# Constants behind kv_3's slabs, q_0 ahead of the norm, rows transposed in two stacks: a fused decoder layer on eight cores

## The chip, the cores and the metric

The kernel runs on the 8 cores of one Trainium2 chip, as one program with its own data on each core. The cores don't talk to each other; they share the memory of their die. The metric is the time of one execution on the device in microseconds, that of the slowest core. The profile is of one execution, and core 4 is the slowest in it, so the rows are core 4's where no other core is named.

Each core has TensorE (PE: matrix products; "PEld" is its loading of the stationary operand), VectorE (DVE), ScalarE (ACT), GpSimd (POOL) and a sync engine (SP) that here issues nearly all DMA transfers, in order. A product's result goes to PSUM. The engines run their own instruction lists and meet at semaphores.

## The reference

One decoder layer is applied to a prompt of 1024 tokens and to 8 single sample tokens, all in f32, with D = 1024:

```python
h = rmsnorm(x, g_pre_mix)
proj = h @ w_in                      # pool channels | q k v o | gates i, f | memory queries | 3 branch gates
# branch A: causal means over 2, 4, 8, 16 tokens, minus the token, times w_pool
# branch B: mLSTM with 4 heads of 256
#   b = cumsum(log_sigmoid(f)); running maximum m; weights exp(b_t - b_s + i_s - m_t)
# branch C: attention of 4 heads to 256 memory tokens, kv = rmsnorm(mem, g_mem) @ w_mem_kv
merged = sum(gate_b * (branch_b @ w_br_b))
x = x + rmsnorm(merged @ w_out, g_post_mix)
f = jnp.square(jax.nn.relu(rmsnorm(x, g_pre_mlp) @ w_ff1)) @ w_ff2
x = x + rmsnorm(f, g_post_mlp)
```

`rmsnorm(x, g)` is x over the root of the mean of its squares over D, times g.

## The kernel before

Each core computes 128 prompt tokens (16 of each block of 128) and one sample token: N = 130 columns with one of padding. The weights come as **slabs** of 128 x 1024 f32 (512 KB, two of them for a pair of 128 output features) from one stream, through a ring of 9 buffers, `slab_raw`. Slab n can be loaded once TensorE has finished with slab n - 9. There are 178 slabs, and the work on them is cut into **units** that `unit_order` lists; every engine walks the same list and does its own part of each unit. So the list sets the order of all queues. It begins

kv_0, no, q_0, kv_1, nm, q_1, kv_2, nh, kv_3, q_2, q_3, xq_0, xq_1, g_0, vt, ...

- **kv_i** (slabs 0 and 1; 4 and 5; 8 and 9; 10 and 11 for i = 0 to 3): keys and values of the memory tokens. They are computed in split precision: ScalarE writes the high part of a slab (`slab_hi`), VectorE the rest (`slab_lo`), and TensorE makes products of both. `split_range` says how far ahead in the list an engine splits slabs. The splits of a unit come at the head of VectorE's and ScalarE's part of an earlier one: those of kv_3 stand at the head of q_1.
- **no, nm, nh**: sums of squares over the features for the norms of x, of the memory and of the halo (the tokens in front of each run of 16), as products with a matrix of ones. Then ScalarE takes the root, and VectorE the reciprocal (`r_own`, `mem_r`, `halo_r`). For nm and nh VectorE first adds the eight blocks of squares down to two (`add_squares`); no takes all eight.
- **q_i, xq_i, g_i, o_i**: projections of two slabs, 16 products of 130 columns. q_0 and q_1 use `x_g` (x times its gain) and are scaled afterwards with `r_own`; the others use `hn`, which VectorE makes from `x_g` and `r_own`.
- **gv**: the core's own 128 value features and 10 gate features. GpSimd copies `gate_w` from it and scales it to `gv_g`.
- **tr, ac, bc**: the mLSTM's gates. tr turns them into rows of 1024 tokens on 5 partitions; ScalarE copies `row_f`; VectorE scans it to `row_b` (sum), makes `row_a`, scans `row_m` (maximum) and makes `row_w` = `row_a` less the last of `row_m`. ac turns the four rows back into columns by blocks of 128 tokens, VectorE copies those to `a_col` and spreads them, and bc broadcasts them by products. In the list they stand as g_3, tr, g_4, g_5, dg, ac, g_6, bc, g_7; ac first does seven products of g_6 (`put_ahead`), and bc seven of g_7.

PSUM has four slots of two banks, which the units take in turn: unit u waits until the result of unit u - 4 has been taken.

The sync queue loads the first slabs with the memory and x, then slabs 2 to 8 and the halo, and then slab by slab, with the constants ahead of kv_3's first slab (number 10).

Of the kernel before, what the change touches and what calls it, by code (L numbers as in the profile page):

```python
# [11 lines left out]
P = 128  # L12
# [34 lines left out]
def unit_order():  # L47
    units = [("kv", 0), ("no",), ("q", 0), ("kv", 1), ("nm",), ("q", 1), ("kv", 2), ("nh",), ("kv", 3), ("q", 2), ("q", 3)]
# [117 lines left out]
def parts(s):  # L166
# [43 lines left out]
    ("row_a", [5, T], F32, DECAY, DECAY), ("row_f", [5, T], F32, DECAY, DECAY), ("row_b", [5, T], F32, DECAY, DECAY),  # L210
    ("row_m", [5, T], F32, DECAY, DECAY), ("row_w", [5, T], F32, DECAY, DECAY), ("tok_m", [P, BLOCKS, 4], F32, DECAY, DECAY),
# [49 lines left out]
def hybrid_layer(nc, d):  # L261
    with ExitStack() as ctx:
# [9 lines left out]
        def sem(name):  # L272
            return ctx.enter_context(nc.semaphore(name))
# [31 lines left out]
        s_x_sq = sem("x_squared")  # L305
        s_halo_sq = sem("halo_squared")
# [6 lines left out]
        s_row_w = sem("row_w_ready")  # L313
        s_yx_dec = sem("yx_of_the_sample")
# [111 lines left out]
        def _(sp):  # L426
# [60 lines left out]
        def _(pool):  # L487
# [16 lines left out]
            pool.tensor_tensor(b["gain2"][:, :], b["vec"][:, V_POST:V_POST + KD], b["vec"][:, V_MLP:V_MLP + KD], ALU.mult).then_inc(s_gain, 1)  # L504
            for u, name in enumerate(UNITS):
# [11 lines left out]
                elif name == ("k", 0, 0, 0):  # L517
# [3 lines left out]
                    pool.tensor_copy(b["key_hl"][:, :, :, 0:GV], b["gv_hl"][:, :, :, :].bitcast(F32)).then_inc(s_gv_copy, 1)  # L521
                elif name == ("bc",):
# [92 lines left out]
        def _(pe):  # L615
# [63 lines left out]
            for u, name in enumerate(UNITS):  # L679
# [5 lines left out]
                if kind == "no":  # L685
                    for k in range(KD):
                        pe.wait_ge(s_x_sq, k // 4 + 1)
                        last = pe.matmul(bank(u, 0)[:, 0:N], b["ones"][:, :], b["sq_own"][:, k, :], start=k == 0, stop=k == KD - 1)
# [119 lines left out]
                elif kind == "ac":  # L808
# [359 lines left out]
        def _(dve):  # L1168
# [147 lines left out]

            for u, name in enumerate(UNITS):
                kind = name[0]
                if kind == "no":
                    splits(split_range(done[0], u, LOW_AHEAD))  # L1320
                    dve.wait_ge(*summed(name))
                    step(dve.reciprocal(b["r_own"][:, :], b["std_own"][:, :]))
                    continue
# [13 lines left out]
                if kind == "q" and i < 2:  # L1337
# [233 lines left out]
                if name == ("q", 0):  # L1571
                    add_squares(b["mem_sq"], (s_mem_sq, 2), s_mem_sum)
                    for e in range(2):
                        q = slice(4 * e, 4 * e + 4)
                        dve.tensor_tensor(b["hn"][:, q, :], b["x_g"][:, q, :], b["r_own"][:, :].unsqueeze(1).to_broadcast([P, 4, N]), ALU.mult)\
                           .then_inc(s_hn_row, 1)
                    dve.wait_ge(s_hn_row, 2)
                    dve.tensor_copy(b["hnd"][:, :, :], b["hn"][:, :, OWN:N]).then_inc(s_hnd, 1)
                elif name == ("q", 1):
# [169 lines left out]
```

## Time and profile before

| | us |
|---|---|
| runs: median of 3 (lowest, highest) | 436.85 (433.87, 457.73) |
| the profiled execution's own time | 436.61 |
| its span on the slowest core (core 4) | 434.7 |
| TensorE busy, core 4 | 421.3 |
| VectorE, ScalarE, GpSimd busy | 180.3, 116.4, 55.4 |
| granted TensorE clock, mean | 0.988 |
| DMA | 102.94 MB, 237 GB/s |
| gv has landed and GpSimd begins on it, core 4 | 31.62 |

The span is the time from the first to the last instruction on a core; the execution's time is 1.9 us longer. A granted clock of 1.00 is 2.4 GHz and one of 0.50 is 1.2 GHz. A granted clock below 1.00 stood behind nh on cores 1, 3, 4, 5 and 7. The cores one by one, with the longest wait of TensorE after its start (ahead of nh in each) and the start of q_2 behind kv_3:

| core | span | wait ahead of nh | q_2 starts |
|---|---|---|---|
| 0 | 431.4 | 1.20 | 45.90 |
| 1 | 431.6 | 2.39 | 47.84 |
| 2 | 429.5 | 3.44 | 47.06 |
| 3 | 431.6 | 2.42 | 49.13 |
| 4 | 434.7 | 3.68 | 51.96 |
| 5 | 432.8 | 3.66 | 50.39 |
| 6 | 429.1 | 1.58 | 46.74 |
| 7 | 431.2 | 2.19 | 48.72 |

### The profile page before, as it was taken

Reading aid. Unit: us, or ns where it says so; the run is one execution under the profiler, and the core shown is the slowest. Engines: PE = TensorE matmul, PEld = TensorE weight load, DVE = VectorE, ACT = ScalarE, POOL = GpSimd, SP = SyncE. Lnnn points to the kernel's source line nnn. Section 1 sums busy time; section 2 is a strip of 40 time slices with the busy share of each in tenths; the row PEclk is TensorE's granted clock in tenths of the full one; section 3 lists DMA queues with packets and bytes.
Section 4 is the critical chain, followed back from the end, with each engine's and each line's share of the span. In section 5 each row is a group of like instructions: output and inputs, shape, how many; then the busy total and the mean of one; then the engine's idle time right before and its main releaser. Section 6 shows DMA issues by size and latency. Waiting matters only on the chain.

```text
span 434.7 us, 9215 instructions; the slowest of 8 cores (429.1 to 434.7 us)
## 1 busy us (share of the span) xinstructions
PE 421.3 (97%) x3420; PEld 411.6 (95%) x3420; DVE 180.3 (41%) x382; ACT 116.4 (27%) x241; POOL 55.4 (13%) x76
## 2 busy tenths in 40 slices
PE   8996999999999999999999999999999999999993
PEld 8895899999999999999999999999999999999992
DVE  1687477768975265853306223313422222000003
ACT  2845103358244413875213200002300000000010
POOL 0002002010000005360003000360250000000010
PEclk9999799999999999999999999999999999999998
DMA  7999689771389577996225998898989999999941
GB/s 161 339 318 329 227 247 296 227 208 63 105 240 284 152 240 206 178 313 233 96 98 155 294 293 230 264 286 262 286 279 294 296 281 297 289 295 291 291 180 49
DMA packets 30726, 102.94 MB, mean 237 GB/s; under 512 B 5724, under 2 KB 5980, under 8 KB 30300
## 3 DMA queue, kind: packets, MB, share of 16 engines
q1 hardware_dynamic: 30252, 101.29, 76.4%
q10 hardware_dynamic: 432, 1.07, 0.8%
q8 instruction: 29, 0.48, 0.5%
q14 instruction: 13, 0.11, 0.1%
HBM read 99.51 MB, written 2.83 MB: 235 GB/s over the span
## 4 chain that ended last, share of the span: by engine, by line
PE 89%; DMA 5%; SPq 3%; DVE 1%; issue 1%; ACT 1%; DVEq 0%; ACTq 0%
PE psum L635 45%; PE psum L930 13%; DMA slab_raw<-w_stream 5%; PE psum L854 3%; PE psum L762 3%; PE psum L856 3%; PE psum L855 3%; PE psum L793 3%; PE psum L794 3%; PE psum L795 3%; PE psum L625 2%; SPq L454 1%; PE psum L658 1%; PE psum L626 1%; SPq L438 1%
## 5 line engine op out<-in xcount | busy, mean ns | idle before, releaser
L635 PE MATMUL psum<-hn,slab_raw 128*128 128x130 f32 x640 | 73.4, 275 | 0.0
L635 PEld LDWEIGHTS psum<-hn,slab_raw 128*128 128x128 f32 x640 | 72.5, 190 | 0.6 <-issue 0.5
L635 PE MATMUL psum<-x_g,slab_raw 128*128 128x130 f32 x576 | 65.2, 275 | 0.0
L635 PEld LDWEIGHTS psum<-x_g,slab_raw 128*128 128x128 f32 x576 | 64.8, 190 | 0.1
L930 PE MATMUL psum<-f,slab_raw 128*128 128x130 f32 x512 | 57.5, 274 | 0.0
L930 PEld LDWEIGHTS psum<-f,slab_raw 128*128 128x128 f32 x512 | 57.4, 190 | 0.0
L1182 DVE TENSOR_TENSOR slab_lo<-slab_raw,slab_hi 128x1024 fp32r<-128x1024 f32 (+1 forms) x26 | 29.5, 1144 | 19.5 <-ACT slab_hi L953 8.4
L854 PE MATMUL psum<-score_hi,slab_hi 128*128 128x450 f32 (+7 forms) x88 | 29.0, 330 | 0.0
L855 PE MATMUL psum<-score_lo,slab_hi 128*128 128x450 f32 (+7 forms) x88 | 27.9, 317 | 0.0
L856 PE MATMUL psum<-score_hi,slab_lo 128*128 128x450 f32 (+7 forms) x88 | 27.8, 318 | 0.0
L793 PE MATMUL psum<-key_hl,slab_hi 128*128 128x256 f32 (+6 forms) x88 | 27.1, 308 | 0.0
L794 PE MATMUL psum<-key_hl,slab_hi 128*128 128x256 f32 (+6 forms) x88 | 27.1, 308 | 0.0
L795 PE MATMUL psum<-key_hl,slab_lo 128*128 128x256 f32 (+6 forms) x88 | 27.0, 307 | 0.0
L956 ACT ACTIVATE slab_hi<-slab_raw 128x1024 fp32r<-128x1024 f32 x22 | 23.2, 1057 | 14.2 <-DMA slab_raw<-w_stream 14.2
L625 PE MATMUL psum<-mem_hl,slab_hi 128*128 128x512 f32 x64 | 25.3, 429 | 0.3 <-DVE slab_lo L1182 0.3
L1237 DVE COPY f_t<-psum 128x260 f32<-128x260 f32 x16 | 6.9, 429 | 39.8 <-PE psum L635 39.8
L626 PE MATMUL psum<-mem_hl,slab_lo 128*128 128x256 f32 x64 | 19.0, 296 | 0.0
L1237 DVE COPY w_f<-psum 128x260 f32<-128x260 f32 x3 | 1.3, 428 | 41.1 <-PE psum L930 41.1
L1002 ACT ACTIVATE w_sq<-w_f 128x260 f32<-128x260 f32 x3 | 1.3, 419 | 62.6 <-DVE w_f L1237 62.6
L854 PEld LDWEIGHTS psum<-score_hi,slab_hi 128*128 128x128 f32 x88 | 16.7, 190 | 0.6
L855 PEld LDWEIGHTS psum<-score_lo,slab_hi 128*128 128x128 f32 x88 | 16.8, 190 | 0.5
L856 PEld LDWEIGHTS psum<-score_hi,slab_lo 128*128 128x128 f32 x88 | 16.7, 189 | 0.5
(315 smaller groups left out, 637.9 us busy)
## 6 DMA issues: line engine op xcount, KB each, us to landing
slab_raw<-w_stream SPq DMA_DIRECT2D x176, 512.0 KB, 5.7
mem<-mem SPq DMA_DIRECT2D x2, 512.0 KB, 10.0
o_kv<-kv_t SPq DMA_DIRECT2D x1, 1024.0 KB
state_t<-state_t SPq DMA_DIRECT2D x1, 1024.0 KB, 7.5
slab_raw<-w_own SPq DMA_DIRECT2D x2, 512.0 KB, 5.2
o_C_s<-state_t SPq DMA_DIRECT2D x1, 1024.0 KB
gv_raw<-gv SPq DMA_DIRECT2D x1, 552.0 KB, 14.0
x_own<-x_own SPq DMA_DIRECT2D x2, 260.0 KB, 10.9
```

The lines of the kernel that those rows point to most:

```text
L625: pe.matmul(out[:, 0:2 * width], hi(n, c), moving, start=first, stop=False)
L626: return pe.matmul(out[:, 0:width], lo(n, c), moving[:, 0, :], start=False, stop=last)
L635: last = pe.matmul(bank(u, e)[:, 0:width], b["slab_raw"][:, n % RING, P * c:P * c + P], moving(k), start=k == 0, stop=k == blocks - 1)
L793: pe.matmul(out, hi(n, k), key_hi, start=first, stop=False)
L794: pe.matmul(out, hi(n, k), key_lo, start=False, stop=False)
L795: last = pe.matmul(out, lo(n, k), key_hi, start=False, stop=end)
L854: pe.matmul(out, hi(n, s), b["score_hi"][:, cols], start=s == 0, stop=False)
L855: pe.matmul(out, hi(n, s), b["score_lo"][:, cols], start=False, stop=False)
L856: last = pe.matmul(out, lo(n, s), b["score_hi"][:, cols], start=False, stop=end)
L930: last = pe.matmul(bank(u, e)[:, 0:N], b["slab_raw"][:, m % RING, P * k:P * k + P], b["f"][:, KD * c + k, :], start=c == 0 and k == 0, sto ...
L956: act.activation(b["slab_hi"][:, i % HI_RING, :], b["slab_raw"][:, n % RING, :], ACT.Copy).then_inc(s_hi, 1)
L1182: dve.tensor_tensor(out, full, high.bitcast(F32), ALU.subtract).then_inc(sem_, 1)
```

## The change

It has three parts, which don't need each other.

1. **Sync queue.** gv and the eight constants are loaded ahead of the first slab of q_3 (number 14), behind slabs 10 to 13, instead of ahead of slab 10.
2. **Order of the first norm.** In the list q_0 stands ahead of no. GpSimd adds the second four blocks of x's squares to the first four, and no makes 4 products. VectorE's taking of q_0 (`first_q`: q_f, hn and hnd) moves to no, since it needs `r_own`. The additions of the memory's squares come at q_0's place and those of the halo's at the end of nm.
3. **Rows in two stacks.** `row_b` and `row_m` share a tile of 37 partitions (0 to 4 and 32 to 36), `row_a` and `row_w` another. GpSimd clears both once tr is done, and VectorE's first scan waits for that. ac makes 16 transposes of [37 x 128] instead of 32 of [5 x 128], into both banks of its slot; VectorE takes them in two copies, and first copies the last of `row_m` to `m_last`.

```diff
-    units = [("kv", 0), ("no",), ("q", 0), ("kv", 1), ("nm",), ("q", 1), ("kv", 2), ("nh",), ("kv", 3), ("q", 2), ("q", 3)]
+    units = [("kv", 0), ("q", 0), ("no",), ("kv", 1), ("nm",), ("q", 1), ("kv", 2), ("nh",), ("kv", 3), ("q", 2), ("q", 3)]
...
-                if first and name == ("kv", 3):
+                if first and name == ("q", 3):
                     sp.dma_start(b["gv_raw"][:, :, :], d["gv"]).then_inc(s_own, 16)
...
+            pool.wait_ge(s_x_sq, 2)
+            pool.tensor_tensor(b["sq_own"][:, 0:4, :], b["sq_own"][:, 0:4, :], b["sq_own"][:, 4:8, :], ALU.add).then_inc(s_x_sum, 1)
...
+                elif name == ("tr",):
+                    pool.wait_ge(*pe_done(name))
+                    for rows in ("rows_aw", "rows_bm"):
+                        pool.memset(whole(b[rows]), 0.0).then_inc(s_rows_clear, 1)
...
-                    for k in range(KD):
-                        pe.wait_ge(s_x_sq, k // 4 + 1)
-                        last = pe.matmul(bank(u, 0)[:, 0:N], b["ones"][:, :], b["sq_own"][:, k, :], start=k == 0, stop=k == KD - 1)
+                    pe.wait_ge(s_x_sum, 1)
+                    for k in range(4):
+                        last = pe.matmul(bank(u, 0)[:, 0:N], b["ones"][:, :], b["sq_own"][:, k, :], start=k == 0, stop=k == 3)
...
-                    for e, row in ((3, "row_b"), (0, "row_a"), (2, "row_m"), (1, "row_w")):
-                        of_queries = row in ("row_b", "row_m")
-                        if row == "row_w":
+                    for e, rows in ((1, "rows_bm"), (0, "rows_aw")):
+                        if e == 0:
                             pe.wait_ge(s_row_w, 1)
                         for s in range(BLOCKS):
-                            at = 64 * e + 8 * (BLOCKS - 1 - s if of_queries else s)
-                            last = pe.transpose(bank(u, 0)[:, at:at + 5], b[row][:, P * s:P * (s + 1)], b["ident"][0:5, 0:5])
+                            at = 64 * (BLOCKS - 1 - s if e else s)
+                            last = pe.transpose(bank(u, e)[:, at:at + 37], b[rows][:, P * s:P * (s + 1)], b["ident"][0:37, 0:37])
...
+                    dve.wait_ge(s_rows_clear, 2)
...
+                    step(dve.tensor_copy(b["m_last"][:, :], b["rows_bm"][32:37, T - 1:T]))
+                    dve.tensor_scalar(row_w, row_a, b["m_last"][:, 0:1], None, ALU.subtract).then_inc(s_row_w, 1)
...
-                elif name == ("q", 1):
+                if name == ("nm",):
                     add_squares(b["halo_sq"], (s_halo_sq, 1), s_halo_sum)
```

VectorE, from q_1's neighbourhood on, before: kv_1's result, nm's reciprocal and scaling of keys and values, then the split of kv_3's two slabs, q_1's result and the two additions of the halo's squares.

```order
L1346 TENSOR_TENSOR kv_t<-psum,kv_t 128x512
L1352 RECIPROCAL mem_r<-mem_std 128x256
L1315 TENSOR_TENSOR kv_t<-kv_t,mem_r 128x512 x2
L1182 TENSOR_TENSOR slab_lo<-slab_raw,slab_hi 128x1024 x2
L1338 TENSOR_TENSOR q_f<-psum,r_own 128x260
L1219 TENSOR_TENSOR halo_sq<-halo_sq 128x512
L1221 TENSOR_TENSOR halo_sq<-halo_sq 128x256
```

There the additions stand last. The same stretch of VectorE's list in the changed kernel:

```order
L1366 TENSOR_TENSOR kv_t<-psum,kv_t 128x512
L1372 RECIPROCAL mem_r<-mem_std 128x256
L1321 TENSOR_TENSOR kv_t<-kv_t,mem_r 128x512 x2
L1225 TENSOR_TENSOR halo_sq<-halo_sq 128x512
L1227 TENSOR_TENSOR halo_sq<-halo_sq 128x256
L1188 TENSOR_TENSOR slab_lo<-slab_raw,slab_hi 128x1024 x2
L1358 TENSOR_TENSOR q_f<-psum,r_own 128x260
```

The additions have moved ahead of the split of kv_3's slabs. The sync queue before, from slabs 2 to 8 on:

```order
L438 DMA slab_raw<-w_stream 128x1024 x7
L447 DMA x_halo<-x_halo 128x1024
L438 DMA slab_raw<-w_stream 128x1024
L452 DMA gv_raw<-gv 128x1104
L454 DMA bias<-bias 128x10
...
L455 DMA pool_buf<-pool_buf 128x4x15
L438 DMA slab_raw<-w_stream 128x1024 x6
L457 DMA h_row<-x_row 128x1024
```

Slab 9 is followed by gv and eight constants, then slabs 10 to 15. The sync queue in the changed kernel:

```order
L439 DMA slab_raw<-w_stream 128x1024 x7
L448 DMA x_halo<-x_halo 128x1024
L439 DMA slab_raw<-w_stream 128x1024 x5
L453 DMA gv_raw<-gv 128x1104
L455 DMA bias<-bias 128x10
...
L456 DMA pool_buf<-pool_buf 128x4x15
L439 DMA slab_raw<-w_stream 128x1024 x2
L458 DMA h_row<-x_row 128x1024
```

Slabs 9 to 13 now go ahead of gv and the constants, and two slabs between these and the rows h and g.

## Rows read from the trace of the kernel before

**Rows 1.** The page, part 1: busy us (share of the span) and instructions.

```profile
PE 421.3 (97%) x3420; PEld 411.6 (95%) x3420; DVE 180.3 (41%) x382; ACT 116.4 (27%) x241; POOL 55.4 (13%) x76
```

**Rows 2.** Timeline, TensorE: start, us, engine, line, operation, tiles [idle before <-releaser].

```profile
18.28 1.95 PE L688 MATMUL psum<-sq_own,ones 128*128 128x130 f32 x16
20.07 3.74 PE L635 MATMUL psum<-x_g,slab_raw 128*128 128x130 f32 x32
23.57 0.48 PE L625 MATMUL psum<-mem_hl,slab_hi 128*128 128x512 f32 x1
...
29.27 1.03 PE L694 MATMUL psum<-mem_sq,ones 128*128 128x256 f32 x4
30.13 3.74 PE L635 MATMUL psum<-x_g,slab_raw 128*128 128x130 f32 x32
...
43.17 1.19 PE L694 MATMUL psum<-halo_sq,ones 128*128 128x128 f32 x4 [3.68 <-DVE halo_sq L1221]
44.02 0.77 PE L625 MATMUL psum<-mem_hl,slab_hi 128*128 128x512 f32 x1
...
51.96 18.06 PE L635 MATMUL psum<-hn,slab_raw 128*128 128x130 f32 x160
```

**Rows 3.** Windows: stretch, its length, busy us of each engine, PEclk, DMA share, GB/s.

```profile
44.00:46.00 2.00, 2.00 (x8) 1.71 (x8) 1.80 (x3) 0.37 (x1) 0.00 (x0) 0.50 0.97 336
```

**Rows 4.** The chain that ended last, in order of time: start, us, what.

```profile
17.50 0.66 SPq L452
...
25.14 2.80 SPq L438
28.03 11.01 DMA slab_raw<-w_stream
```

**Rows 5.** Timeline, ScalarE: the splits of slabs 9 and 10, each waiting for its landing.

```profile
30.26 1.06 ACT L956 ACTIVATE slab_hi<-slab_raw 128x1024 fp32r<-128x1024 f32 x1 [2.24 <-DMA slab_raw<-w_stream]
...
37.10 1.06 ACT L956 ACTIVATE slab_hi<-slab_raw 128x1024 fp32r<-128x1024 f32 x1 [3.99 <-DMA slab_raw<-w_stream]
```

**Rows 6.** Timeline, VectorE: kv_1's first low part, kv scaled, halo squares added.

```profile
21.62 1.23 DVE L1182 TENSOR_TENSOR slab_lo<-slab_raw,slab_hi 128x1024 fp32r<-128x1024 f32 x1 [1.69 <-ACT slab_hi L956]
...
35.48 1.29 DVE L1315 TENSOR_TENSOR kv_t<-kv_t,mem_r 128x512 f32<-128x512 f32 x2 [0.17 <-DVE mem_r L1352]
...
41.82 0.68 DVE L1219 TENSOR_TENSOR halo_sq<-halo_sq 128x512 f32<-128x512 f32 x1
```

**Rows 7.** The tile slab_raw, 0 to 80 us: from issue to landing.

```profile
DMA to landing us min/median/max: 3.5/10.3/16.1
```

**Rows 8.** Timeline, VectorE of core 5: the low part of slab 9.

```profile
29.67 3.11 DVE L1182 TENSOR_TENSOR slab_lo<-slab_raw,slab_hi 128x1024 fp32r<-128x1024 f32 x1 [0.77 <-ACT slab_hi L956]
```

**Rows 9.** Timeline, GpSimd of core 5: gv_g.

```profile
29.67 2.03 POOL L510 TENSOR_TENSOR gv_g<-gv_raw,vec 128x1104 f32<-128x1104 f32 x1
```

**Rows 10.** Timeline, TensorE: tr, g_4 behind it, ac's first transposes, g_6 behind the last.

```profile
149.39 1.04 PE L806 MATMUL psum<-ident,gates_s 128*37 128x128 f32 x8
150.26 7.33 PE L635 MATMUL psum<-hn,slab_raw 128*128 128x130 f32 x64
...
159.76 0.66 PE L818 MATMUL psum<-ident,row_b 5*128 5x5 f32 x8
...
161.83 3.85 PE L635 MATMUL psum<-hn,slab_raw 128*128 128x130 f32 x32
```

**Rows 11.** Timeline, GpSimd at the kernel's start: a clear of 128 columns.

```profile
1.20 0.21 POOL L489 MEMSET ones<- 128x128 f32 x1
```

**Rows 12.** Timeline, VectorE: the first scan, and row_w.

```profile
151.64 2.28 DVE L1441 TENSOR_TENSOR_SCAN row_b<-ones,row_f 5x1024 f32<-5x1024 f32 x1 [2.73 <-ACT row_f L1086]
...
157.73 0.74 DVE L1447 TENSOR_SCALAR row_w<-row_a,row_m 5x1024 f32<-5x1024 f32 x1
```

**Rows 13.** Timeline, TensorE of core 0: g_6 behind ac.

```profile
155.69 5.50 PE L635 MATMUL psum<-hn,slab_raw 128*128 128x130 f32 x32
```

**Rows 14.** Windows, core 0, columns as in rows 3.

```profile
156.00:158.00 2.00, 2.00 (x11) 2.00 (x11) 1.79 (x6) 0.45 (x2) 0.38 (x1) 0.50 0.27 47
```

More of the change, by code:

```diff
@@ L209 @@
     ("scores", [P, SCORES], F32, SCO, CTX), ("decay", [P, SCORES], F32, DECAY, DECAY), ("score_hi", [P, VALUES_AND_SCORES], F32R, DECAY, CTX), ("score_lo", [P, VALUES_AND_SCORES], F32R, DECAY, CTX),
[L210 to L211 removed]
+    ("row_f", [5, T], F32, DECAY, DECAY), ("rows_aw", [37, T], F32, DECAY, DECAY), ("rows_bm", [37, T], F32, DECAY, DECAY), ("m_last", [5, 1], F32, DECAY, DECAY), ("tok_m", [P, BLOCKS, 4], F32, DECAY, DECAY),
     ("spread", [P, 2, COLS], F32, DECAY, DECAY), ("a_col", [P, 4, BLOCKS, 8], F32, DECAY, DECAY),
@@ L1315, in scale_kv, with first_q @@
                 dve.tensor_tensor(t, t, b["mem_r"][:, :].unsqueeze(1).to_broadcast([P, 2, MEM]), ALU.mult).then_inc(s_kv, 1)
+            def first_q(u):
+                dve.tensor_tensor(b["q_f"][:, 0:2, :], both(u)[:, :, 0:N], b["r_own"][:, :].unsqueeze(1).to_broadcast([P, 2, N]), ALU.mult)\
+                   .then_inc(s_free[u % SLOTS], 1)
+                for e in range(2):
+                    q = slice(4 * e, 4 * e + 4)
+                    dve.tensor_tensor(b["hn"][:, q, :], b["x_g"][:, q, :], b["r_own"][:, :].unsqueeze(1).to_broadcast([P, 4, N]), ALU.mult)\
+                       .then_inc(s_hn_row, 1)
+                dve.wait_ge(s_hn_row, 2)
+                dve.tensor_copy(b["hnd"][:, :, :], b["hn"][:, :, OWN:N]).then_inc(s_hnd, 1)
             for u, name in enumerate(UNITS):
@@ L1336, in _ @@
                 pair = slice(2 * i, 2 * i + 2)
-                if kind == "q" and i < 2:
+                if name == ("q", 0):
+                    add_squares(b["mem_sq"], (s_mem_sq, 2), s_mem_sum)
+                elif name == ("q", 1):
                     dve.tensor_tensor(b["q_f"][:, pair, :], both(u)[:, :, 0:N], b["r_own"][:, :].unsqueeze(1).to_broadcast([P, 2, N]), ALU.mult)\
@@ L1440, in _ @@
                     dve.wait_ge(s_row_f, 1)
-                    step(dve.tensor_tensor_scan(b["row_b"][:, :], b["ones"][0:5, 0:1].to_broadcast([5, T]), b["row_f"][:, :], 0.0, ALU.mult, ALU.add))
-                    dve.tensor_tensor(b["row_a"][:, :], rows_a, b["row_b"][:, :], ALU.subtract).then_inc(free, 1)
+                    row_b, row_a, row_m, row_w = b["rows_bm"][0:5, :], b["rows_aw"][0:5, :], b["rows_bm"][32:37, :], b["rows_aw"][32:37, :]
+                    dve.wait_ge(s_rows_clear, 2)
@@ L1443, in _ @@
+                    step(dve.tensor_tensor_scan(row_b, b["ones"][0:5, 0:1].to_broadcast([5, T]), b["row_f"][:, :], 0.0, ALU.mult, ALU.add))
+                    dve.tensor_tensor(row_a, rows_a, row_b, ALU.subtract).then_inc(free, 1)
                     dve.wait_ge(*summed(name))
-                    dve.tensor_tensor_scan(b["row_m"][:, :], b["ones"][0:5, 0:1].to_broadcast([5, T]), b["row_a"][:, :], 0.0, ALU.mult, ALU.max)\
-                       .then_inc(s_row_m, 1)
+                    dve.tensor_tensor_scan(row_m, b["ones"][0:5, 0:1].to_broadcast([5, T]), row_a, 0.0, ALU.mult, ALU.max).then_inc(s_row_m, 1)
@@ L1449, in _ @@
+                    dve.tensor_tensor(b["m_out"][:, :], b["m_last"][0:4, :], b["rows_bm"][0:4, T - 1:T], ALU.add).then_inc(s_m_out, 1)
                 elif kind == "ac":
                     dve.wait_ge(*pe_done(name))
-                    dve.tensor_copy(b["a_col"][:, :, :, 0:5], bank(u, 0)[:, 0:256].rearrange("p (e s c) -> p e s c", e=4, c=8)[:, :, :, 0:5])\
-                       .then_inc(free, 1)
+                    for e in range(2):
+                        last = dve.tensor_copy(b["a_col"][:, 2 * e:2 * e + 2, :, 0:5].rearrange("p r s c -> p s r c"),
+                                               bank(u, e).rearrange("p (s r c) -> p s r c", r=2, c=32)[:, :, :, 0:5])
@@ L1453, in _ @@
+                    last.then_inc(free, 1)
                     dve.wait_ge(*summed(name))
                     dve.tensor_tensor(b["tok_m"][:, :, :], b["a_col"][:, 2, :, 0:4], b["a_col"][:, 3, :, 0:4], ALU.add).then_inc(s_floor_arg, 1)
-                    spread(0, b["a_col"][:, 2, :, 0:4])
+                    spread(0, b["a_col"][:, 3, :, 0:4])
                     dve.wait_ge(s_w_end, 1)
@@ L1568, in _ @@
                         dve.tensor_tensor(b["w_f"][:, q, :], b["w_f"][:, q, :], b["x1"][:, q, :], ALU.add).then_inc(s_y_out, 1)
[L1571 to L1578, printed above, removed]
-                elif name == ("q", 1):
+                if name == ("nm",):
                     add_squares(b["halo_sq"], (s_halo_sq, 1), s_halo_sum)
```

5 lines of the change are left out of this document (3 added, 2 removed).

## The prediction

> **What bounds the kernel now.** I read the page's part 1 first: TensorE is busy 97% of the span [rows 1], so a change pays only where it takes matmul work away, or time in which TensorE stands still or runs slowly. The spans of the cores come next (the table of the cores, above): the fastest needs 429.1 us and the slowest, core 4, 434.7. TensorE's timeline on core 4 shows why [rows 2]: up to kv_2 it runs without a gap, then it waits 3.68 us ahead of nh for the sum of halo_sq. Behind that wait the granted clock is 0.50 (1.2 GHz instead of 2.4) [rows 3], so nh takes 43.17 to 44.02 and kv_3 44.02 to 51.96, 7.94 us, where kv_1 at full clock took 5.70 (23.57 to 29.27). From q_2 on nothing waits until the last unit. The stall with its slow clock costs 3.68 + (7.94 - 5.70) + 0.42 (half of nh's 0.85) = 6.34 us here; the table of the cores shows 1.2 to 3.7 us of waiting on the others.
>
> The chain of waits tells who makes the sum late [rows 4]. The sync queue issues gv and eight constants from 17.50 on and comes to kv_3's slabs only at 25.14; the second of them lands at 28.03 + 11.01 = 39.04. ScalarE and VectorE split it, and only behind that split does VectorE add the halo's squares, at 41.82 [rows 6]. The squares themselves are no reason, since nothing but queue order keeps VectorE from adding them: it is free at 35.48 + 1.29 = 36.77 [rows 6].
>
> **The change, part by part, on core 4.**
>
> Order of q_0 and no. q_0 needs only x_g and two slabs, so it starts at 18.28 in no's place. no comes behind it with 4 products instead of 8: half of 20.07 - 18.28 = 1.79, 0.9 us less. kv_1 could begin at 18.28 + 3.50 + 0.90 = 22.68 (q_0's 3.50 is 20.07 to 23.57), but the low part of its first slab is ready at 21.62 + 1.23 = 22.85 [rows 6], which this change doesn't move. So kv_1 starts at 22.85, 0.7 us earlier than before: of 0.9 us, 0.2 turns into a new wait, short enough to leave the clock. GpSimd's addition of half the squares has no row; the nearest is gv_g with 1104 columns in 2.03 us [rows 9], by which 520 columns take 1.0 us, and 1.5 if it is stretched as far as slab_lo on core 5, to 3.11 per 1104. no read the squares at 18.28 without a wait, so they are there by then, and the sum by 19.8 at the latest, 2 us ahead of its use at 21.8. VectorE now does r_own behind the sums of mem_sq instead of ahead of them; q_f, hn and hnd end where they did, and q_f frees q_0's PSUM slot about 28.2, where q_1 (now four units behind) wants it at 29.4. If that cover were gone, q_1 would wait by the difference.
>
> Halo sum and constants. Units follow at the old pace: nm at 22.85 + 5.70 = 28.55, q_1 at 29.41 (nm is 29.27 to 30.13), kv_2 at 32.91, nh at 38.61. The sum of halo_sq now follows mem_r's scaling: 36.77 + 1.35 (41.82 to 43.17, the same two additions) = 38.12, before nh asks. Half a microsecond is all the cover there is, and it hangs on slab 9, whose landing at 30.26 [rows 5] starts the work ahead of it; slab 9 keeps its place in the queue. kv_3's slabs are issued right behind it. With a full queue slabs land 1.9 us apart (37.10 to 39.04 [rows 4, 5]), so slab 10 is there by 33 and slab 11 by 35, while VectorE comes to them at 38.1. Its first low part then ends near 38.1 + 0.1 + 1.23 = 39.45, kv_3 wants it at 39.04: 0.4 us of waiting. kv_3 ends, and q_2 starts, at 39.45 + 5.70 = 45.15 instead of 51.96: **6.8 us** less, the 0.7 from above among them.
>
> What the constants now delay. Their issue takes 25.14 - 17.50 = 7.6 us of the sync queue, now behind slab 13, which is issued when kv_1's first tile is done (25.7). So slab 14 goes out at 33.4. It is needed by q_3 at 45.15 + 3.6 = 48.8. From issue to landing a slab took 3.5, 10.3 in the median and at worst 16.1 us [rows 7]: 43.7 likely, 49.5 at worst, a wait of 0.7. I take none. VectorE's pooling, the first reader of the constants, starts behind q_2.
>
> gv_g's new neighbour. gv now lands behind four more slabs, some 4 x 1.9 us later, so GpSimd, which began on it at 31.62 (the table), begins near 39, and gv_g runs beside VectorE's low parts of kv_3. On core 5 the two met: slab_lo took 3.11 us instead of 1.23 while gv_g ran [rows 8, 9], 1.9 us of delay. On core 4 it was gv_g that took longer and slab_lo kept 1.23. If the second low part is hit, it is ready at 42.6 where kv_3 asks for it at 42.3; if the first, kv_3 starts 1.9 us late. I take nothing, since most cores' low parts lie ahead of gv or have slack, and keep 1.9 (3.8 if the clock falls as well) for the range. The Trainium skill (GPSIMD Engine Reference, 1. Specifications) says that GpSimd shares its SBUF interfaces with VectorE and contends with VectorE instructions that have two SBUF inputs. slab_lo has two, and core 5's row agrees; by that rule the sum would be 1.9 us less good wherever the two meet.
>
> The transposes. Thirty-two of [5 x 128] take 159.76 to 161.83, 2.07 us, 65 ns each. Sixteen of [37 x 128] load 128 columns of weights as these do, and move 37 columns instead of 5. From below they cost 65 ns each, 1.03 us; from above those of tr, which move 128 columns: 149.39 to 150.26 is 0.87 for 8, 109 ns, 1.74 us [rows 10]. 37 is nearer to 5, so I take 1.03: **1.0 us** less. Ahead of it there is more work: VectorE's first scan now waits for two clears of 1024 columns on GpSimd, which start when tr is done at 150.3. A clear of 128 columns takes 0.21 [rows 11]; if all of it scales with columns two take 3.4 us, and without a fixed 0.1 of each 1.8: ready at 152.1 to 153.7, against 151.64 when the scan started [rows 12]. The scans shift by 0.5 to 2.1 us and m_last's copy adds 0.25. row_w was ready at 158.47 and will be at 159.2 to 160.8; the rows_aw transposes start at 159.76 + 0.52 = 160.3. So it is hidden at my value, and costs 0.5 us at the far end. The second copy to a_col is 0.2 us on VectorE; spread was ready 1.3 us ahead of bc.
>
> **Sum.** 6.8 + 1.0 = 7.8 us off the profiled execution's 436.61: **428.8 us**. Its 436.61 is the median of the runs shown (436.85) but for 0.2. By the table of the cores the others come out close: core 3 saves 4.2 + 1.0 of 431.6. So no other core holds the time up by more than a microsecond.
>
> **Rivals.**
>
> (a) The wait moves to kv_3. If a low part meets gv_g on the slowest core, or the halo sum misses its 0.5 us, TensorE stands for 1 to 2 us and the clock may fall again: before nh five cores lost it after 2.19 to 3.68 us of waiting, three (1.20, 1.58 and 3.44) kept it. That gives 430.7 to 433. For: VectorE is without a gap from 33.6 to 40.7. Against: each needs a meeting within half a microsecond.
>
> (b) The clock falls elsewhere. Core 0 kept its clock at 40 us, but lost it behind the transposes of ac: granted 0.50 at 156 [rows 14], and g_6 took 5.50 us [rows 13] where core 4 needed 3.68 up to bc: 1.7 us. With the other fall gone, one core in eight may still have this: 428.8 + 1.7 = 430.5 if it is core 4 or 3. The Trainium skill (TensorE: Matmul & The Clock Gate, Part 4: PE-mode transpose) says that transposes don't count as busy time in the way matmuls do. Core 0's row agrees; by that rule fewer transposes make the fall rarer.
>
> (c) Nothing is gained, because the sum stays late: if slab 9 landed 4 us later the stall would be back whole. 436 less the 1.0 of ac. Against: slab 9 is untouched, and the program's order does put the addition ahead of the split.
>
> (d) Slower. Slabs 14 and up sit behind 7.6 us of constants and the rows h and g. If these small packets held back each slab so that q_3, xq_0 and xq_1 (seven slabs) wait 1.1 us each, with the clock at half between, then 11 us of work take 22: 436.6 - 7.8 + 7.7 + 11 = 447. It decides from about 50 us, when slab 14 would have to land; the worst landing seen gives 49.5.
>
> **Numbers.** Forecast 0.58, (a) 0.17, (b) 0.15, (c) 0.06, (d) 0.04. The range goes from 427.0 (a core with less tail, clock kept throughout) to 432.8. A measurement of this kernel can tell about 2% from no change: faster by over 2% means under 428.1, which lies 0.7 us under my forecast, so 0.24; slower than 2% only (d), 0.04; the rest 0.72.
>
> **What would show it.** In the profile after: TensorE's wait on halo_sq gone on every core; 1.00 granted from 40 to 50 us; q_2 starting near 45; the first split of kv_3 done near 34 on ScalarE; 16 transposes in about 1.0 us, with row_w ahead of them. I am wrong if a wait on slab_lo or a slab's landing stands where the halo's was, or if the clock's low stretch turns up elsewhere on most cores.

## The result and the profile after

| | before | after |
|---|---|---|
| median of the runs, us (lowest, highest) | 435.65 (433.87, 457.73) | 429.71 (429.03, 429.81) |
| ratio to before (95% interval) | | 0.9874 (0.9827 to 0.992) |
| the profiled execution, us | 436.61 | 429.81 |
| spans of cores 0 to 7, us | the table of the cores | 424.9, 427.3, 424.7, 426.9, 426.1, 427.9, 424.5, 426.5 |

The kernel became 1.3% faster: 429.71 us, where 428.8 was forecast. The kernel before has one execution more here than in the table ahead of the prediction. By the ratio the gain is 5.5 us (3.5 to 7.6) of 436.61, where 7.8 was forecast. Executions that were disturbed on one die are left out of the ratios and of all comparisons below. Core 5 is the slowest now. The page's part 1, of core 5, answers to [rows 1]: TensorE is busy 4.8 us less on its slowest core.

```profile
PE 416.5 (97%) x3396; PEld 407.4 (95%) x3396; DVE 182.2 (43%) x384; ACT 116.3 (27%) x241; POOL 57.8 (14%) x79
```

Core 4, for which the sum was made, comes first. TensorE's timeline, against [rows 2]:

```profile
17.91 3.74 PE L642 MATMUL psum<-x_g,slab_raw 128*128 128x130 f32 x32
21.49 1.06 PE L695 MATMUL psum<-sq_own,ones 128*128 128x130 f32 x8
22.75 0.47 PE L632 MATMUL psum<-mem_hl,slab_hi 128*128 128x512 f32 x1 [0.20 <-DVE slab_lo L1188]
...
28.44 1.02 PE L701 MATMUL psum<-mem_sq,ones 128*128 128x256 f32 x4
...
38.50 0.61 PE L701 MATMUL psum<-halo_sq,ones 128*128 128x128 f32 x4
38.86 0.48 PE L632 MATMUL psum<-mem_hl,slab_hi 128*128 128x512 f32 x1
...
44.56 15.72 PE L642 MATMUL psum<-hn,slab_raw 128*128 128x130 f32 x139
```

The wait of 3.68 us ahead of nh is gone, kv_3 takes 5.70 us (38.86 to 44.56) and q_2 starts 7.4 us earlier. The 0.20 us on kv_1's low part is the new wait that the forecast worked out. In the windows the clock of 44 to 46 us, 0.50 in [rows 3], is full:

```profile
44.00:46.00 2.00, 2.00 (x18) 1.91 (x17) 0.89 (x2) 0.60 (x1) 0.00 (x0) 1.00 0.90 236
```

The transposes on the same core, against [rows 10]:

```profile
152.29 0.69 PE L824 MATMUL psum<-ident,rows_bm 37*128 37x37 f32 x8
152.81 0.66 PE L824 MATMUL psum<-ident,rows_aw 37*128 37x37 f32 x8
153.40 3.85 PE L642 MATMUL psum<-hn,slab_raw 128*128 128x130 f32 x32
157.08 1.88 PE L831 MATMUL psum<-spread,ones 128*128 128x512 f32 x4
```

Sixteen take 1.11 us (152.29 to 153.40). From the first of them to bc it is 4.79 or 4.80 us on all eight cores, where it was 5.75 before, and 7.4 on core 0, which lost the clock. What stands ahead of them, GpSimd's clears and VectorE's scan and row_w (now in rows_aw), against [rows 12]; two timelines:

```profile
143.07 0.94 POOL L528 MEMSET rows_aw<- 37x1024 f32 x1 [57.23 <-PE psum L813]
143.96 0.94 POOL L528 MEMSET rows_bm<- 37x1024 f32 x1
```

```profile
145.01 2.28 DVE L1463 TENSOR_TENSOR_SCAN rows_bm<-ones,row_f 5x1024 f32<-5x1024 f32 x1 [3.58 <-POOL rows_bm L528]
...
151.34 0.74 DVE L1469 TENSOR_SCALAR rows_aw<-rows_aw,m_last 5x1024 f32<-5x1024 f32 x1
```

The scan does wait for the clears, and row_w still ends at 152.08, 0.7 us before its transposes.

Core 5 is where the time now ends. TensorE, then GpSimd and VectorE, then the chain that ended last:

```profile
36.54 0.61 PE L701 MATMUL psum<-halo_sq,ones 128*128 128x128 f32 x4
...
39.31 0.76 PE L632 MATMUL psum<-mem_hl,slab_hi 128*128 128x512 f32 x1 [2.16 <-DVE slab_lo L1188]
...
46.53 1.73 PE L642 MATMUL psum<-hn,slab_raw 128*128 128x130 f32 x14
```

```profile
35.66 0.25 POOL L512 COPY gate_w<-gv_raw 128x80 f32<-128x80 f32 x1 [19.33 <-DMA gv_raw<-gv]
35.87 2.21 POOL L513 TENSOR_TENSOR gv_g<-gv_raw,vec 128x1104 f32<-128x1104 f32 x1
```

```profile
35.68 0.51 DVE L1227 TENSOR_TENSOR halo_sq<-halo_sq 128x256 f32<-128x256 f32 x1
36.12 4.18 DVE L1188 TENSOR_TENSOR slab_lo<-slab_raw,slab_hi 128x1024 fp32r<-128x1024 f32 x2
```

```profile
36.12 3.06 DVE slab_lo L1188
39.17 0.14 issue
39.31 0.76 PE psum L632
```

gv_g begins 0.25 us ahead of kv_3's first low part, which takes 3.06 us instead of 1.2. TensorE stands 2.16 us and then loses the clock, so that kv_3 needs 7.22 us (39.31 to 46.53) instead of 5.70, by the windows:

```profile
38.00:40.00 2.00, 0.69 (x2) 0.63 (x3) 2.00 (x2) 0.00 (x0) 0.08 (x1) 0.82 1.04 341
40.00:42.00 2.00, 2.00 (x8) 1.71 (x7) 1.90 (x5) 0.00 (x0) 0.00 (x0) 0.50 1.08 262
```

That is 2.16 + 1.52 = 3.7 us: rival (a), on core 5, whose q_0 starts earliest of the eight (16.39, 17.91 on core 4). On core 1 a second new wait stands ahead of xq_0, behind 180 to 195 GB/s from 40 to 46 us although the DMA engines count as 0.88 to 1.01 busy:

```profile
52.97 7.29 PE L642 MATMUL psum<-hn,slab_raw 128*128 128x130 f32 x63 [1.24 <-DMA slab_raw<-w_stream]
```

```profile
42.00:44.00 2.00, 2.00 (x13) 1.74 (x13) 1.76 (x2) 0.00 (x0) 0.00 (x0) 1.00 0.98 195
44.00:46.00 2.00, 2.00 (x19) 1.95 (x18) 0.64 (x1) 0.60 (x1) 0.00 (x0) 1.00 1.01 195
```

### The profile page after: what moved, and what is told of

The parts are those of the page before. It is cut to its first block, busy times and chain, and to the rows that moved or that the text cites. A ratio compares the mean times of both kernels' runs of the same rounds, so it can differ in the third digit from the quotient of the medians.

```text
span 427.9 us, 9169 instructions; the slowest of 8 cores (424.5 to 427.9 us)
## 1 busy us (share of the span) xinstructions
PE 416.5 (97%) x3396; PEld 407.4 (95%) x3396; DVE 182.2 (43%) x384; ACT 116.3 (27%) x241; POOL 57.8 (14%) x79
## 4 chain that ended last, share of the span: by engine, by line
PE 92%; DMA 3%; DVE 2%; issue 1%; ACT 0%; DVEq 0%; POOL 0%; ACTq 0%; POOLq 0%; SPq 0%
PE psum L642 46%; PE psum L936 13%; PE psum L860 3%; PE psum L769 3%; PE psum L862 3%; PE psum L861 3%; DMA slab_raw<-w_stream 3%; PE psum L800 3%; PE psum L801 3%; PE psum L802 3%; PE psum L685 2%; PE psum L632 2%; PE psum L633 1%; PE psum L665 1%; PE psum L871 1%
## 5 line engine op out<-in xcount | busy, mean ns | idle before, releaser
L1188 DVE TENSOR_TENSOR slab_lo<-slab_raw,slab_hi 128x1024 fp32r<-128x1024 f32 (+1 forms) x26 | 31.2, 1213 | 14.6 <-ACT slab_hi L959 5.6
L632 PE MATMUL psum<-mem_hl,slab_hi 128*128 128x512 f32 x64 | 24.4, 418 | 2.2 <-DVE slab_lo L1188 2.2
L632 PEld LDWEIGHTS psum<-mem_hl,slab_hi 128*128 128x128 f32 x64 | 12.8, 200 | 5.2 <-issue 2.3
```

Source lines behind the costliest of these rows:

```text
L632: pe.matmul(out[:, 0:2 * width], hi(n, c), moving, start=first, stop=False)
L1188: dve.tensor_tensor(out, full, high.bitcast(F32), ALU.subtract).then_inc(sem_, 1)
```

## The experiments

Four questions: what made the stall ahead of nh, what each part is worth, what the two new waits cost, and why the rows are worth more than their transposes. The time is that of the slowest of eight cores, on which chance waits fall differently each time, so the table has the mean span of a core too. Medians, ratios and means are over the compared executions. The experiments were run on four chips: halo_first, const_late, old_rows and gv_waits on one, changed_again, rows_only, rows_hg_late and both_later on another, order_only and eight_products on a third, early_constants and changed_third on a fourth. The kernel before had medians of 436.7 to 437.0 us and mean cores of 432.0 to 432.3 on them.

| kernel | median us | ratio (95%) | mean core |
|---|---|---|---|
| before (on the fourth chip) | 436.72 | | 432.1 |
| changed (first measurement) | 429.71 | 0.9874 (0.9827 to 0.992) | 425.9 |
| changed_again | 431.88 | 0.9879 (0.9834 to 0.9923) | 426.8 |
| changed_third | 431.05 | 0.9886 (0.9857 to 0.9916) | 427.2 |
| halo_first | 432.64 | 0.9889 (0.986 to 0.9918) | 428.7 |
| const_late | 435.38 and 436.12 | | 431.5 |
| rows_only (part 3 alone) | 435.58 | 0.9979 (0.9955 to 1.0003) | 431.1 |
| order_only (part 2 alone) | 432.99 | 0.9894 (0.9862 to 0.9926) | 428.6 |
| old_rows (parts 1 and 2) | 434.06 | 0.9923 (0.989 to 0.9956) | 428.8 |
| early_constants (parts 2 and 3) | 431.29 | 0.9879 (0.9859 to 0.9899) | 426.8 |
| eight_products | 431.73 | 0.9879 (0.9846 to 0.9911) | 427.3 |
| gv_waits | 429.93 | 0.983 (0.9804 to 0.9857) | 426.5 |
| rows_hg_late | 429.83 | 0.9842 (0.9822 to 0.9863) | 426.4 |
| both_later | 429.85 | 0.9838 (0.9821 to 0.9856) | 426.4 |

**halo_first**: the kernel before with one line moved.

```diff
-                elif name == ("q", 1):
+                elif name == ("nm",):
                     add_squares(b["halo_sq"], (s_halo_sq, 1), s_halo_sum)
```

> The kernel before, with one edit: VectorE adds the halo's squares at the end of nm, ahead of the split of kv_3's slabs; the constants stay ahead of slab 10. Theory A (the queue order on VectorE made the stall): the sum stands at 38.1 on core 4, nh asks at 39.4, and the low parts of slabs 10 and 11 (39.5 and 41.6 in the trace of before) are in time for kv_3 at 39.8 and 42.6, so the stall goes whole: about 430.3 us. Theory B (the late slabs made it, as the chain of waits reads): the wait moves from nh to kv_3's low parts, 1 to 3 us with a slow clock, and the time stays at 434 or more.

Measured: 432.64 us, and no wait on halo_sq on any core. What is left is a short wait on kv_3's low part, longest on core 5:

```profile
39.71 0.61 PE L694 MATMUL psum<-halo_sq,ones 128*128 128x128 f32 x4
...
41.28 0.47 PE L625 MATMUL psum<-mem_hl,slab_hi 128*128 128x512 f32 x1 [0.96 <-DVE slab_lo L1182]
```

q_2 starts at 44.23 to 47.02. One line gives 3.4 us on the mean core. Theory A had the wait right and the time too low by 2.3 us: core 5, the slowest, also waits 0.84 us for kv_1's low part, and on core 4 the clock falls behind ac.

**const_late**: the kernel before with part 1 alone.

```diff
-                if first and name == ("kv", 3):
+                if first and name == ("q", 3):
```

> The kernel before, with one edit: gv and the constants are loaded behind slab 13; VectorE still adds the halo's squares behind the split of kv_3's slabs. Theory A: the split is early, but it and q_1's result still stand ahead of the additions, so the sum comes near 41.1 where nh asks at 39.4; 1.5 to 2 us of waiting stay on most cores, more where gv_g meets a low part: 432 to 434 us. Theory B: the stall goes, 430.3 us.

Measured: 436.12 and 435.38 us in the two executions that can be compared, and all eight cores still wait for halo_sq, 1.09 to 3.06 us. The queue order alone is not the whole reason: on seven cores gv_g now meets the additions. GpSimd and VectorE on core 2:

```profile
37.35 2.03 POOL L510 TENSOR_TENSOR gv_g<-gv_raw,vec 128x1104 f32<-128x1104 f32 x1
```

```profile
37.13 0.42 DVE L1338 TENSOR_TENSOR q_f<-psum,r_own 128x260 f32<-128x260 f32 x1
37.47 2.46 DVE L1219 TENSOR_TENSOR halo_sq<-halo_sq 128x512 f32<-128x512 f32 x1
```

That addition took 0.68 us without gv_g [rows 6], so 1.6 to 1.8 of these waits are the meeting, and 0.1 to 1.4 would be left without it. Both theories had the time lower (432 to 434, and 430.3). The run doesn't show that early slabs could not have cured the stall; it shows that this edit does not.

**rows_only**: the kernel before with part 3 alone.

```diff
+                    for e, rows in ((1, "rows_bm"), (0, "rows_aw")):
...
+                            last = pe.transpose(bank(u, e)[:, at:at + 37], b[rows][:, P * s:P * (s + 1)], b["ident"][0:37, 0:37])
```

> The kernel before with the third part alone (two stacks of 37, clears on GpSimd). By the sum from ac to bc each core saves 1.0 us (5.75 to 4.8) with no wait ahead of ac: the kernel before less 1.1, ratio 0.997. If the 32 transposes are what takes the clock behind ac, no core shows 7.4 us from ac to bc any more, where 1 of 8 did before, 1 of 8 with the halo's sum first, and 5 of 8 with the old rows in the changed kernel.

Measured: ratio 0.9979 (0.9955 to 1.0003), mean core 1.0 us shorter, 4.79 to 4.81 us from ac to bc on all cores. The halo wait stands at 1.59 to 3.18 us, and its scatter over the cores nearly hides 1.0 us in the slowest.

**old_rows**: the changed kernel without part 3 (the diff above, undone).

> The changed kernel with the third part undone: five rows on 5 partitions, 32 transposes in ac, no clears on GpSimd. By the sum ac takes 1.0 us more on each core: 430.7. The rival with the clock: on one or two cores the granted clock falls to 0.50 behind ac, which costs 1.7 us there: up to 432.5 if it is a slow core. If the clears and the longer scans had cost something, undoing them would give a part back: under 430.2.

Measured: 434.06 us, more than the 430.7 and the 432.5 that were expected. Behind ac five of the eight cores lose the clock, not one or two; TensorE on core 0 (to be read against the four rows of ac above):

```profile
151.42 0.66 PE L821 MATMUL psum<-ident,row_b 5*128 5x5 f32 x8
...
152.93 0.63 PE L821 MATMUL psum<-ident,row_w 5*128 5x5 f32 x8
153.49 5.50 PE L638 MATMUL psum<-hn,slab_raw 128*128 128x130 f32 x32
158.82 1.88 PE L828 MATMUL psum<-spread,ones 128*128 128x512 f32 x4
```

and its windows:

```profile
152.00:154.00 2.00, 2.00 (x30) 1.98 (x29) 0.33 (x1) 0.00 (x0) 0.00 (x0) 0.97 0.46 178
154.00:156.00 2.00, 2.00 (x11) 2.00 (x11) 1.67 (x5) 0.45 (x2) 0.58 (x1) 0.50 0.53 111
```

From ac to bc that is 7.40 us, against 5.75 on the other three. By the profiles, 32 transposes of [5 x 128] were followed by a fall of the clock on 11 of 40 cores (before 1, halo_first 1, const_late 0, old_rows 5, order_only 4); 16 of [37 x 128] on 0 of 72. Core 2 sets the profiled execution's time (435.45 us; its span is 433.6, the next 429.1). Its wait for xq_0's slab was the longest of all runs, and the granted clock is 0.50 behind it too (56 to 58 us), so that it needs 5.4 us more from q_2 to ac than the others:

```profile
55.00 5.25 PE L638 MATMUL psum<-hn,slab_raw 128*128 128x130 f32 x30 [3.49 <-DMA slab_raw<-w_stream]
```

**order_only**: the kernel before with part 2 alone (unit_order, GpSimd's addition, first_q at no, the two add_squares moved).

> The kernel before with the second part alone: q_0 ahead of the first norm, half of its squares added by GpSimd, the memory's and the halo's squares added earlier; constants ahead of kv_3 and the rows turned as before. Theory A (the place of the halo's sum in VectorE's list made the stall): no wait on the halo's squares; kv_3 waits 0.4 to 1 us on its low part, whose slab lands behind the constants; 432.6 as with the halo's sum moved alone, less 0.2 to 0.9 for the shorter first norm, 431.5 to 432.5, ac at its old length. Rival B (the constants' place in the queue is what the halo's sum needed too): the stall stays on some cores and the time is above 434. If the clock falls behind ac on more than one core, 433 to 434 in either.

Measured: ratio 0.9894, mean core 428.6, and the clock falls behind ac on four cores. Theory A, with two exceptions. The first is core 0, the slowest (432.5): slab 4 lands late, kv_1 waits 2.01 us for its low part, and the clock falls there. TensorE and the windows:

```profile
24.97 0.47 PE L628 MATMUL psum<-mem_hl,slab_hi 128*128 128x512 f32 x1 [2.01 <-DVE slab_lo L1185]
```

```profile
26.00:28.00 2.00, 2.00 (x9) 1.71 (x8) 1.90 (x4) 0.35 (x1) 0.00 (x0) 0.50 1.01 358
```

The second is core 6, which still waits for the halo's sum, since gv_g meets kv_2's low part ahead of it. GpSimd, VectorE and TensorE there:

```profile
32.43 2.03 POOL L513 TENSOR_TENSOR gv_g<-gv_raw,vec 128x1104 f32<-128x1104 f32 x1
```

```profile
32.44 3.10 DVE L1185 TENSOR_TENSOR slab_lo<-slab_raw,slab_hi 128x1024 fp32r<-128x1024 f32 x1 [1.35 <-ACT slab_hi L959]
```

```profile
40.54 0.68 PE L697 MATMUL psum<-halo_sq,ones 128*128 128x128 f32 x4 [1.09 <-DVE halo_sq L1224]
```

**eight_products**: the changed kernel with no's sum by eight products and without GpSimd's addition.

```diff
-                    pe.wait_ge(s_x_sum, 1)
-                    for k in range(4):
+                    for k in range(KD):
+                        pe.wait_ge(s_x_sq, k // 4 + 1)
```

> The changed kernel, with the first norm's sum made by eight products again and without GpSimd's addition; q_0 stays ahead of it. It tells what the halving of the sum's products is worth by itself. Theory A: TensorE is the bound up to kv_1, and eight products cost 0.9 us more, of which kv_1's wait on its low part (0.20 us on core 4, 0.64 on core 1, up to 1.2 in one run) takes back 0.2 to 0.9; no wait on x's squares anywhere; 429.9 to 430.9. Rival B: the landing of slab 5 sets the start of kv_1, so nothing changes (429.7), and the wait ahead of kv_1 is gone. The waits for a slab at 52 to 55 us stay in either, with 1 to 3 us on one core.

Measured: on core 5 no takes 1.71 us (21.42 to 23.13) where it took 0.81 in the changed kernel, and no core waits for kv_1's low part. So 0.9 us it is. How much of it comes back as that wait differs from core to core: in the profiles of the nine kernels with four products kv_1 waited 0.20 to 2.01 us for a low part on 22 of 72 cores, on five of them over 0.9 us (1.16 to 2.01). The ratio can't be told from the changed kernel's. The time is above the 430.9 that was expected. In the profile the slowest core, 0 (429.1), has a loss of another kind: its clock falls at 138 to 142 us, ahead of tr.

```profile
140.00:142.00 2.00, 2.00 (x11) 2.00 (x11) 0.54 (x2) 0.57 (x3) 0.00 (x0) 0.50 0.00 0
```

The same stands on core 7 of const_late and on cores 2 and 3 of rows_only, behind 16 products of 2 columns in each; it costs 1.6 to 1.7 us (109.35 to 109.44 from q_2 to ac instead of 107.73), and no edit here explains it.

**changed_again**: the changed kernel, no edit, on the chip of the next two.

> The changed kernel itself, unedited, as the measure for the other kernels of this group. By its first runs 429.7 us, with a wait of 1 to 2 us on one or two cores, either on kv_3's low part (gv_g) or on a slab of xq_0 near 53 us.

Measured: 429.57 to 433.09 us in the six executions compared. In the profile core 0 waits 1.34 us for xq_0's slab and core 7 1.20 us for kv_1's low part. These times lie above the 429.03 to 429.81 of the first measurement.

**gv_waits**: the changed kernel; GpSimd begins on gv only behind kv_3's low parts.

```diff
+                    pool.wait_ge(*low_ready(11))
```

> The changed kernel, with one wait more: GpSimd begins on gv only when VectorE has written both low parts of kv_3. If core 5's wait of 2.16 us with its slow clock came from gv_g meeting slab_lo, it goes, no core waits on kv_3's low part for more than 0.3 us, and the slowest core becomes one of those at 427: 0.6 us less, about 429.1. If the low part was slow for another reason (DMA writes, PSUM), one of the eight cores again shows a slab_lo of over 2 us and the time stays at 429.7.

Measured: 429.93 us, ratio 0.983, where 429.1 was expected. kv_3's low parts take 2.35 us for the two on all cores, and the longest wait for one is 0.45. The slab wait remains, 1.32 us on core 2, and 1.14 on core 3:

```profile
53.74 6.50 PE L643 MATMUL psum<-hn,slab_raw 128*128 128x130 f32 x56 [1.14 <-DMA slab_raw<-w_stream]
```

**rows_hg_late**: the changed kernel with the two rows h and g (loaded to all 128 partitions) further back.

```diff
-                if first and name == ("xq", 0):
+                if first and name == ("g", 0):
```

> The changed kernel with h_row and g_row (512 KB each) loaded ahead of g_0's first slab instead of xq_0's. The waits of 1.2 to 3.5 us on a slab at 52 to 55 us, seen on one or two cores in each trace with the constants late, should go, since 1 MB less stands ahead of slabs 16 to 19: 0.5 to 1 us less than the changed kernel. If the constants' small packets are what holds the slabs up, the stretch of 180 to 200 GB/s stays at 40 to 46 us, and slab 16 or 17 is still waited for on some core.

Measured: 429.83 us (429.27 to 430.93). No wait for a slab is over 0.17 us. The windows of core 1, to be read against those of the changed kernel above:

```profile
42.00:44.00 2.00, 2.00 (x13) 1.74 (x12) 1.90 (x5) 0.00 (x0) 0.00 (x0) 1.00 0.96 297
44.00:46.00 2.00, 2.00 (x14) 1.74 (x12) 1.83 (x2) 0.00 (x0) 0.00 (x0) 1.00 0.75 262
```

The other wait is still there, on core 1:

```profile
41.15 0.47 PE L632 MATMUL psum<-mem_hl,slab_hi 128*128 128x512 f32 x1 [1.36 <-DVE slab_lo L1188]
```

**both_later**: both of these edits.

> Both edits: GpSimd begins on gv only behind kv_3's low parts, and h_row and g_row are loaded ahead of g_0. If the two waits are what separates the slowest core from the others, no core waits for more than 0.7 us behind no, all spans lie within about 1.5 us, and the time is 428.5 to 429.2. If not, it stays at the changed kernel's.

Measured: 429.85 us (429.28 to 430.19). Behind kv_1 TensorE waits nowhere longer than 0.45 us up to q_2, and at most 0.28 for a slab after it. Yet the expectation failed: kv_1 waits 1.16 us for its low part on core 7, the spans lie 3.4 us apart, not 1.5, and the time is above 429.2. The slowest core (0, 428.2) starts q_0 at 19.49, 2.6 us later than the fastest (2, 424.8; 16.92), so most of what still separates them is there before q_0 begins. On the same chip five of the changed kernel's six compared executions took longer than the longest of these. The intervals of the ratios overlap, and the changed kernel's first measurement was as low as both_later. The three variants can't be told from each other, so the two waits are not shown to add up.

**early_constants** and **changed_third**: the changed kernel without part 1 (const_late's line undone), beside the changed kernel.

> The changed kernel without its first part: gv and the eight constants go ahead of kv_3's first slab again; the order of the first norm and the two stacks stay. The kernels so far leave open what the first part is worth: the other two parts with and without the first had the same mean span of a core (428.8 and 428.6 us) where rows were turned as before. Theory A: the first part is worth nothing by the mean core, 426 to 427 us; it trades kv_3's wait on its low part (0.4 to 1.2 us here, with gv_g now beside kv_2's low part, and a late halo sum of about 1 us where the two meet) for the wait for a slab at 52 to 55 us. No wait for a slab here; 430.0 to 431.5. Rival B: the late slabs of kv_3 hold up the halo's sum or kv_3 by 2 us and more with the clock falling, 432 to 434, and the first part is worth 1.5 to 3 us. In either the clock stays up behind ac on all cores.

> The changed kernel without an edit, beside the kernel that lacks its first part, on the same chip and in the same rounds. By theory A the two can't be told apart (ratio of each to the kernel before 0.982 to 0.988); by rival B this one is 1.5 to 3 us faster. A core or two with a wait of 1 to 2.2 us on kv_3's low part or for a slab at 52 to 55 us in either theory, and no wait on the halo's squares.

Measured: 431.29 and 431.05 us, ratios 0.9879 and 0.9886, mean core 426.8 and 427.2. Theory A holds. Without part 1 there is no wait for halo_sq and none for a slab, and kv_3 waits at most 0.42 us (core 3); on core 2 it is 0.40. On cores 2 and 4 kv_1 waits 1.48 and 1.49 us for its low part, so chance waits are left here as well. changed_third has none of the waits of 1 us and more that were expected, 0.47 at most. Core 2 of early_constants:

```profile
39.55 0.61 PE L701 MATMUL psum<-halo_sq,ones 128*128 128x128 f32 x4
...
40.56 0.48 PE L632 MATMUL psum<-mem_hl,slab_hi 128*128 128x512 f32 x1 [0.40 <-DVE slab_lo L1188]
```

## Why the forecast came out as it did

**The sum was made for one core.** On core 4, where the stall had been the longest of the eight, it came out to within a microsecond (8.6 us saved, 7.8 forecast). The others had less to lose: the mean core gained 4.9 to 6.2 us. I wrote that no other core would hold the time up by more than a microsecond; core 5 ends 1.8 us and core 1 1.2 us behind core 4. That the time is only 0.9 us above the forecast is partly luck: changed_again and changed_third have medians of 431.88 and 431.05, 3.1 and 2.3 us above it, with one execution at 434.61.

**The halo's stall: the mechanism was right, its share of the change was not separated.** The sum is at hand before nh on all cores (36.96 + 0.43 = 37.39 on core 4, 38.12 forecast), both splits of kv_3 are done at 34.5 on ScalarE and q_2 starts at 44.56, with 45.15 forecast: 7.4 us instead of 6.8, since kv_3 waited for no low part there (0.4) and the start was earlier (17.91 against 18.28 in no's place). But the forecast put the additions' place and the constants' place into one step. halo_first shows that the additions' place is enough (mean core 3.4 us), and beside changed_third early_constants shows nothing that the first part of the change is worth once they have moved (mean core 426.8 and 427.2).

**q_0 ahead of no**: 0.9 us, with 0.20 given back on kv_1's low part on core 4, as worked out. On other cores it was up to 0.64 in this profile and up to 2.01, with the clock, in order_only; that term was read from core 4 alone and undersized. The mean core doesn't show this step: 428.6 in order_only, 428.7 in halo_first, though three cores more lost the clock behind ac in order_only. GpSimd's addition took 1.74 to 1.96 us here and 1.30 to 2.06 over all profiles, where 1.0 to 1.5 was estimated from gv_g, and stayed hidden.

**What the constants delay: the step that missed.** I took no wait, and looked at slab 14 alone. It was in time. Slab 16, the first of xq_0, comes behind the constants and behind the rows h and g: on core 1 the queue reaches it at 37.17, its landing at 52.97 is up to 15.8 us later, and q_3 ends at 51.73. The price is 1.24 us there, 1.34 in changed_again, nothing in changed_third, and 3.49 in old_rows. That the constants and the rows h and g together make it is likely, not shown: with both in front of slab 16, 5 of 48 cores waited over 1 us for a slab, with either moved (rows_hg_late, both_later, early_constants) none of 24, which chance alone could give.

**gv_g's neighbour: taken as nothing, 3.7 us on core 5.** The bound of 3.8 us that was kept for the range was the size. It decides the slowest core: 427.9 against 426.1 on core 4. Rival (a) thus took place beside the forecast's own mechanism. It cost little of the forecast because core 5 was ahead: in spite of it q_2 starts at 46.53, only 2.0 us behind core 4's, and without it core 1 (427.3) would have ended last. It is rare: in the six kernels of this order that leave gv_g free to start at any time, 2 of 48 cores waited over 1 us for kv_3's low part (2.16, and 1.36 in rows_hg_late).

Two of VectorE's operations explain when it happens. slab_lo and halo_sq read two tiles of SBUF; in the profiles looked through, whichever of them and gv_g started first kept its time (1.23 and 2.03 us) and the other was longer by about what was left: slab_lo 3.10 behind gv_g (order_only), gv_g 3.01 behind slab_lo (core 4 of the changed kernel). kv_t<-psum,kv_t, which reads PSUM and one tile, kept 0.68 us beside gv_g. The Trainium skill (SBUF — State Buffer, SBUF: two separate sides) says that the one that starts first holds the shared ports for its whole instruction and the other is blocked; these rows agree. My rival (a) had the size from core 5's row [rows 8, 9] but spoke of a "meeting" as an accident; by this rule gv_g needs only to start first, and it lands in just the stretch into which part 1 moves it.

**The transposes.** 1.03 us forecast, 1.11 measured for sixteen, 0.96 less up to bc; rows_only gives 1.0 on the mean core. The clears took 1.88 us for two (1.8 to 3.4 bounded), hidden. What I had as rival (b) is a second gain: with 32 transposes the clock falls behind ac on about half the cores in the new order (9 of 16, old_rows and order_only), which costs 1.65 us (7.40 - 5.75). The forecast had it on one core in eight. old_rows and the changed kernel differ by 1.6 to 2.9 us on the mean core, of which 1.0 is the transposes and 1.65 x 5/8 = 1.0 the clock. Why the fall is so much more frequent than in the old order (2 of 24) stays open. So does the fall ahead of tr (eight_products), which three of the 72 cores with the larger transposes had, and one of the 40 others.

**The others.** (c) and (d) did not occur. The waits for slabs that (d) spoke of exist, 1.1 to 3.5 us on one or two cores of four profiles, and none was near the sum of 18 us that it needed; that sum counted seven slabs, where q_3, xq_0 and xq_1 have six.

## What to carry to other kernels

A stall is made by the order in one queue and fed by several others: move the waiting instruction first and alone, since it may be most of what the change is worth. When a block of small transfers is moved, walk the queue behind it to the first large neighbour too (here the rows h and g), and ask for each slab behind it when it is due. An operation of GpSimd that reads SBUF belongs where VectorE is not about to start one with two SBUF inputs, and a wait on the other's last one is enough to put it there, though the runs here can't tell from chance what that is worth in time.

## What the runs showed of the hardware

- On core 1 of the changed kernel the DMA engines counted as 0.98 to 1.01 busy and moved 195 GB/s while the rows h and g were under way; with the rows later the same core moved 262 to 297 GB/s. Core 0 of the changed kernel moved 320 to 381 in the same stretch, so the rows alone don't set it. Nor does a low rate alone make the wait: core 7 moved 164 to 203 there and waited for no slab. A busy share near 1 says little of how fast the slabs come.
- A [5 x 128] and a [37 x 128] transpose cost nearly the same, 65 and 69 ns. Behind sixteen of the larger no core of 72 lost the clock, behind thirty-two of the smaller 11 of 40.
- GpSimd cleared [37 x 1024] f32 in 0.94 us and added 520 columns to 520 in 1.30 to 2.06, against 2.03 for gv_g's 1104 columns with nothing ahead of it.
